# Softmax parts combined by the ratio of their sums, and five reorderings in one engine's instruction order each

### Which function is being tuned?

```python
def _diff_attn_block(q, qpos, k, v, kpos, slopes, lam):
    s = jnp.einsum('bqhcd,bkhcd->bhcqk', q, k) * (HEAD_DIM ** -0.5)
    s = s - slopes[None, :, None, None, None] * dist      # masked where dist < 0
    p = jax.nn.softmax(s, axis=-1)
    a = p[:, :, 0] - lam * p[:, :, 1]
    return jnp.einsum('bhqk,bkhe->bqhe', a, v)

def _layer(...):
    z = _rmsnorm(x, norm1_g) @ w_in                        # u | q | k | v
    pool_out = _pool_mix(u_ext, ...)
    o = _diff_attention(q, k_all, v_all, ...)
    o = _rmsnorm(o, subln_g) * (1.0 - lambda_init)
    h = x + jnp.concatenate([pool_out, o], axis=-1) @ w_out
    h = h + _moe(_rmsnorm(h, norm2_g))                     # router, top 4 of 32, clamped SwiGLU experts
    return h

y_prompt, y_sample = _rmsnorm(hp, normf_g), _rmsnorm(hs, normf_g)
```

### What does the change do?

- The two softmax parts were each scaled by their reciprocal sum and then combined (two passes over the row). Now `p1 - lambda (s1/s2) p2` is made in one pass; the factor 1/s1 is left for the norm of the output row, where it scales the squares and the final factor. The squares of the four prompt tiles are summed by ACT, head by head, in place of one square by ACT and one sum by DVE.
- DVE copies the first half of the transposed keys out before it makes the `lo` parts of chunks 8 and 9, and the second half before chunk 10.
- In the router stage DVE makes the normed rows of tile 2 after the gates of tile 0 and not before the `lo` part of the last attention rows; the residuals, routers and gate exponentials are interleaved otherwise.
- The bias products of tiles 3 and 4 move ahead of the first expert's chunks; the row halves of the first two experts are made earlier and later in their engines' order, and one index product stands two chunks later in the first expert's turn.
- ACT takes up the square root's table before the final loop.

```diff
@@ -173,6 +173,7 @@
         sel_w1 = sb("sel_w1", [P, P], F32R)
         cst = sb("cst", [P, NCONST])
         st = sb("stats", [P, 64])
+        rsum = sb("reciprocal_sums", [P, 2 * H * 2])
         psc = sb("psc", [P, 4])
         pt = sb("pt", [1, NB * PAGES], I32)
         top = sb("top", [P, 8])
@@ -773,7 +774,14 @@
                     act_e.wait_ge(s_vd, i - 3)
                 if i:
                     act_e.wait_ge(s_os, i)
-                act_e.activation(o_sq, ps[:, 6 + i % 2, :], ACT.Square).then_inc(s_o2, 1)
+                if i < 4:
+                    for h in range(H):
+                        r = 2 * (H * (i % 2) + h)
+                        e = act_e.activation(o_sq[:, P * h:P * h + P], ps[:, 6 + i % 2, P * h:P * h + P], ACT.Square,
+                                             scale=rsum[:, r:r + 1], accum_out=st[:, 28 + h:29 + h])
+                    e.then_inc(s_os, 1)
+                else:
+                    act_e.activation(o_sq, ps[:, 6 + i % 2, :], ACT.Square).then_inc(s_o2, 1)
 
             def o_root(i, n):
                 act_e.wait_ge(s_os, i + 1)
@@ -883,15 +891,15 @@
             h2_out(1)
             o_hi(5)
             gate_exp(0)
+            gate_exp(1)
             h2_out(2)
-            gate_exp(1)
+            gate_exp(2)
             h2_out(3)
-            gate_exp(2)
             act_e.activation(st[:, 60:61], eps, ACT.Sqrt)
             norm2_sums(4)
             act_e.activation(st[:, 61:62], eps, ACT.Exp)
+            gate_exp(3)
             h2_out(4)
-            gate_exp(3)
             gate_exp(4)
 
             def expert_hi(ck, j):
@@ -940,11 +948,11 @@
             act_e.activation(st[:, 62:63], eps, ACT.Gelu_apprx_sigmoid)
             for j in range(RING, W1C):
                 expert_hi(start, j)
-                if j == 6:
-                    rows_hi(1, s_xt, s_xh, x_hi)
             head = Chunks(PRO + W1C, 0)
-            for j in range(3):
-                expert_hi(head, j)
+            expert_hi(head, 0)
+            rows_hi(1, s_xt, s_xh, x_hi)
+            expert_hi(head, 1)
+            expert_hi(head, 2)
             gated(0, 0, W1C)
             gated(0, 1, W1C)
             expert_hi(head, 3)
@@ -993,6 +1001,7 @@
 
             further_blocks(act_e, further)
 
+            act_e.activation(st[:, 58:59], eps, ACT.Sqrt)
             for p, t in enumerate(FINAL):
                 n = TILES[t][1]
                 act_e.wait_ge(s_fy[t], 16)
@@ -1066,11 +1075,13 @@
                     last = v.tensor_copy(k_t[:, 2 * hp + hh, 512:544], ps[:, 2 * hh + 1, 0:32])
                 last.then_inc(s_kte, 1)
 
-            for g in range(RING + 1, 10):
+            for g in range(RING + 1, 8):
                 pro_lo(g)
             k_out(0)
+            pro_lo(8)
+            pro_lo(9)
+            k_out(1)
             pro_lo(10)
-            k_out(1)
             pro_lo(11)
 
             for g in range(4):
@@ -1083,14 +1094,18 @@
 
             def o_squares(i):
 
-                v.wait_ge(s_o2, i + 1)
-                if i > 0:
-                    v.wait_ge(s_on, i)
+                v.wait_ge(s_o2, i - 3)
+                v.wait_ge(s_on, i)
                 v.tensor_reduce(st[:, 28:32], o_sq.rearrange("p (h c) -> p h c", c=P), AX, ALU.add).then_inc(s_os, 1)
 
             def o_recip(i):
                 v.wait_ge(s_or, i + 1)
-                v.reciprocal(st[:, 28:32], st[:, 28:32]).then_inc(s_oc, 1)
+                if i < 4:
+                    link(v.reciprocal(st[:, 28:32], st[:, 28:32]))
+                    firsts = rsum.rearrange("p (n c) -> p c n", c=2)[:, 0, H * (i % 2):H * (i % 2) + H]
+                    v.tensor_tensor(st[:, 28:32], st[:, 28:32], firsts, ALU.mult).then_inc(s_oc, 1)
+                else:
+                    v.reciprocal(st[:, 28:32], st[:, 28:32]).then_inc(s_oc, 1)
 
             def o_lo(i):
                 v.wait_ge(s_oh_, i + 1)
@@ -1120,13 +1135,14 @@
                 nk = P * (i // 4 + 1)
                 p2 = 2 * (i % 2)
                 v.wait_ge(s_e, i + 1)
-                link(v.reciprocal(st[:, 24 + p2:26 + p2], st[:, 24 + p2:26 + p2]))
-                link(v.tensor_tensor(st[:, 25 + p2:26 + p2], st[:, 25 + p2:26 + p2], neglam, ALU.mult))
+                r = 2 * (i % (2 * H))
+                link(v.reciprocal(rsum[:, r:r + 2], st[:, 24 + p2:26 + p2]))
+                link(v.scalar_tensor_tensor(out=st[:, 24 + p2:25 + p2], in0=st[:, 24 + p2:25 + p2], scalar=neglam, in1=rsum[:, r + 1:r + 2],
+                                            op0=ALU.mult, op1=ALU.mult))
                 if i >= 2:
                     v.wait_ge(s_atr, i - 1)
-                link(v.tensor_scalar(aa[:, i % 2, 0:nk], pr[:, p2, 0:nk], st[:, 24 + p2:25 + p2], None, ALU.mult))
-                v.scalar_tensor_tensor(out=aa[:, i % 2, 0:nk], in0=pr[:, p2 + 1, 0:nk], scalar=st[:, 25 + p2:26 + p2],
-                                       in1=aa[:, i % 2, 0:nk], op0=ALU.mult, op1=ALU.add).then_inc(s_a, 1)
+                v.scalar_tensor_tensor(out=aa[:, i % 2, 0:nk], in0=pr[:, p2 + 1, 0:nk], scalar=st[:, 24 + p2:25 + p2],
+                                       in1=pr[:, p2, 0:nk], op0=ALU.mult, op1=ALU.add).then_inc(s_a, 1)
                 v.wait_ge(s_a, i + 1)
 
             def sample_queries():
@@ -1146,8 +1162,6 @@
             for i in range(16):
                 if i + 1 < 16:
                     bias_max(i + 1)
-                if i % 4 == 2 and i >= 6:
-                    o_squares(i // 4 - 1)
                 if i % 4 == 3 and i >= 7:
                     o_recip(i // 4 - 1)
                 weights(i)
@@ -1164,7 +1178,6 @@
             sample_queries()
             o_lo(2)
             page_t(0)
-            o_squares(3)
             page_t(1)
             o_recip(3)
             page_t(2)
@@ -1265,15 +1278,16 @@
             norm2(1)
             residual(3, (3,))
             o_lo(4)
-            norm2(2)
             o_lo(5)
             choose(0)
             residual(4, (0,))
-            norm2(3)
+            norm2(2)
             choose(1)
             residual(4, (1,))
+            norm2(3)
+            residual(4, (2,))
             choose(2)
-            residual(4, (2, 3))
+            residual(4, (3,))
             norm2(4)
             choose(3)
             choose(4)
@@ -1351,20 +1365,20 @@
             w2_bias(0)
             w2_bias(1)
             w2_bias(2)
+            w2_bias(3)
+            rows_lo(0, s_xh, s_xl, first_lo, first_hi)
             expert_lo(start, 1)
-            rows_lo(0, s_xh, s_xl, first_lo, first_hi)
             expert_lo(start, 2)
             expert_lo(start, 3)
             indices(1, 1, base + 1)
-            w2_bias(3)
             w2_bias(4)
             for j in range(RING, W1C):
                 expert_lo(start, j)
-                if j == 6:
-                    rows_lo(1, s_xh, s_xl, x_lo, x_hi)
             head = Chunks(PRO + W1C, 0)
-            for j in range(3):
-                expert_lo(head, j)
+            expert_lo(head, 0)
+            rows_lo(1, s_xh, s_xl, x_lo, x_hi)
+            expert_lo(head, 1)
+            expert_lo(head, 2)
             gating(0, W1C)
             expert_lo(head, 3)
             indices(2, 2, base + 2)
@@ -1373,7 +1387,7 @@
                 ck = Chunks(PRO + W1C, n)
                 for j in range(j0, W1C - 1):
                     expert_lo(ck, j)
-                    if j == 4:
+                    if j == (5 if isinstance(n, int) else 4):
                         indices(n + 3, n + 3, n + (base + 3))
                 rows_lo(n, s_ah, s_al, act_lo, act_hi, 4)
                 for j in range(W1C - 1, PER - 1):
@@ -1672,10 +1686,10 @@
             router(0)
             out_product(4, (0,))
             router(1)
+            out_product(4, (1,))
             h2_transposes(2)
-            out_product(4, (1,))
+            out_product(4, (2,))
             router(2)
-            out_product(4, (2,))
             h2_transposes(3)
             out_product(4, (3,))
             router(3)
@@ -1762,9 +1776,12 @@
             pe.wait_ge(s_gtl, 1)
             for t in range(3):
                 w2_bias(t)
+            pe.wait_ge(s_w2a, 1)
+            w2_bias(3)
             pe.wait_ge(s_ixe, 1)
             x_transposes(0, 1)
-            pe.wait_ge(s_w2a, 3)
+            pe.wait_ge(s_w2a, 4)
+            w2_bias(4)
             start = Chunks(PRO, 0)
             for j in range(W1C):
                 if j == 6:
@@ -1773,17 +1790,12 @@
                 w1(start, j, 0, 1, 1, (first_hi, first_lo))
                 if j == 0:
                     index_product(1)
-                if j == 1:
-                    w2_bias(3)
-                if j == 2:
-                    pe.wait_ge(s_w2a, 4)
-                    w2_bias(4)
             pe.wait_ge(s_w2a, NT)
 
             def body(n):
                 ck = Chunks(PRO + W1C, n)
                 for j in range(W1C):
-                    if j == 2:
```

(1 more changed line is left out.)

### What did one profiled run look like?

The page is one execution under the profiler, slowest core; times in us unless marked ns, Lnnn a source line. Parts: engine busy times, 40 slices in busy tenths (PEclk is TensorE's granted clock), DMA queues, the critical chain, the costliest instruction groups (busy, mean ns, idle before and its releaser), DMA issues.

```text
span 1560.6 us, 23621 instructions
## 1 busy us (share of the span) xinstructions
PE 1461.7 (94%) x7924; PEld 1242.1 (80%) x7925; DVE 1206.5 (77%) x1051; ACT 1010.6 (65%) x907; POOL 499.2 (32%) x437
## 2 busy tenths in 40 slices
PE   6999679878899999999999999999999999999993
PEld 6998358876688888888888888888888888888872
DVE  4313873266698998999898889998999888989992
ACT  4423662244477777777777777777777777777772
POOL 1100000013443334333444443334333444433310
PEclk9999789978899999999999999999999999999996
DMA  8433216527799999999999999999999999999975
GB/s 238 128 110 110 81 51 240 206 101 296 274 354 370 369 367 376 369 367 372 372 379 375 377 378 375 365 368 376 369 362 370 386 371 384 373 375 369 361 281 155
DMA packets 94256, 479.84 MB, mean 307 GB/s; under 512 B 12730, under 2 KB 25546, under 8 KB 44993
## 3 DMA queue, kind: packets, MB, share of 16 engines
q1 hardware_dynamic: 81689, 443.10, 73.7%
q0 software_dynamic: 12528, 36.22, 8.9%
HBM read 461.87 MB, written 26.49 MB: 313 GB/s over the span
## 4 chain that ended last, share of the span: by engine, by line
PE 86%; DVE 6%; DMA 3%; ACT 2%; issue 1%; SPq 1%; POOL 0%; POOLq 0%; DVEq 0%; ACTq 0%
PE ps L1728 66%; PE ps L1436 9%; PE ps L1707 4%; PE ps L1733 2%; DVE lo L1017 2%; PE ps L1701 1%; PE ps L1562 1%; DVE arena L1112 1%; ACT hi L681 1%; DMA arena<-h_rows,idx 1%; DVE stats L1116 1%; PE ps L1612 1%; DMA h_rows<-raw 1%; DMA raw<-cache_v 1%; DMA raw<-w_in 1%
## 5 line engine op out<-in xcount | busy, mean ns | idle before, releaser
L1017 DVE TENSOR_TENSOR lo<-raw,hi 128x2048 fp32r<-128x2048 f32 x268 | 612.4, 2295 | 152.9 <-ACT hi L681 150.8
L681 ACT ACTIVATE hi<-raw 128x2048 fp32r<-128x2048 f32 x268 | 508.9, 1914 | 98.7 <-PE ps L1728 90.9
L1728 PE MATMUL ps<-hi,t_hi 128*128 128x512 f32 x1536 | 442.6, 397 | 11.4 <-DVE lo L1017 3.4
L1728 PE MATMUL ps<-lo,t_hi 128*128 128x512 f32 x1536 | 435.7, 392 | 0.0
L1728 PE MATMUL ps<-hi,t_lo 128*128 128x512 f32 x1536 | 433.8, 391 | 0.0
L1728 PEld LDWEIGHTS ps<-lo,t_hi 128*128 128x128 f32 x1536 | 291.2, 190 | 62.4
L1728 PEld LDWEIGHTS ps<-hi,t_hi 128*128 128x128 f32 x1536 | 285.6, 190 | 68.3 <-issue 8.0
L1728 PEld LDWEIGHTS ps<-hi,t_lo 128*128 128x128 f32 x1536 | 290.1, 189 | 60.7
L1017 DVE TENSOR_TENSOR lo<-arena,hi 128x2048 fp32r<-128x2048 f32 x128 | 293.1, 2290 | 36.2 <-ACT hi L681 36.1
L681 ACT ACTIVATE hi<-arena 128x2048 fp32r<-128x2048 f32 x128 | 245.5, 1918 | 50.4 <-PE ps L1728 50.4
L606 POOL TENSOR_SCALAR t_hi<-cst,rank_c 128x128 fp32r<-128x128 f32 x165 | 216.7, 1327 | 0.0
(11 more groups left out here) (237 smaller groups left out, 1223.8 us busy)
## 6 DMA issues: line engine op xcount, KB each, us to landing
raw<-w SPq DMA_DIRECT2D x256, 1024.0 KB, 7.5
arena<-w SPq DMA_DIRECT2D x128, 1024.0 KB, 8.0
raw<-w_in SPq DMA_DIRECT2D x8, 1024.0 KB, 7.5
raw<-cache_k SPq DMA_DIRECT2D x32, 256.0 KB, 4.9
raw<-cache_v SPq DMA_DIRECT2D x32, 256.0 KB, 5.6
raw<-w_out SPq DMA_DIRECT2D x4, 1024.0 KB, 4.9
raw<-x_prompt SPq DMA_DIRECT2D x4, 512.0 KB, 3.8
arena<-x_prompt POOLq DMA_DIRECT2D x4, 512.0 KB, 5.6
```

The source lines that it names most:

```text
L681: act_e.activation(hi[:, slot, :], raw_at(slot_raw), ACT.Copy).then_inc(s_hi, 1)
L1017: v.tensor_tensor(lo[:, slot, :], raw_at(slot_raw), hi[:, slot, :].bitcast(F32), ALU.subtract).then_inc(s_lo, 1)
L1728: last = pe.matmul(ps[:, base_bank + b, :], lhs[l][:, row, :], r[:, ck.slot(j), at:at + 512], start=first_k and kk == 0 and q == 0, stop=l ...
```

### How long did it take before?

| what | value |
|---|---|
| median of 3 runs (lowest, highest) | 1559.9 us (1558.47, 1563.64) |
| profiled execution, its span | 1562.38 us, 1560.6 us |
| busy in the span: PE, DVE, ACT | 94%, 77%, 65% |
| one turn of the expert loop, from the chain (487.92 to 523.85 us) | 35.93 us |
| exponentials of the last prompt step (ACT) | from 212.61 us |
| one exponential of 128 columns, its sum's read, next one's start | 0.39 us, 0.19 us, 0.45 us after the first |
| one exponential of 512 columns | 0.72 us |

### What happened to the run time?

Run time went down by 1.3%.

The changed kernel takes 1539.34 us (median of 4, 1536.18 to 1542.72) where the kernel before took 1561.03 us in the same comparison; the ratio is 0.9866 with a 95% interval of 0.9836 to 0.9896, so some 21 us less (21.7 us between the two medians). The profiled execution took 1536.63 us, its span is 1534.8 us, 25.8 us less than the span before.

A forecast was written before the change was run, and what follows sets the result against it. The prediction took the expert loop as bound by PE and untouched, so only what stands before it and the last microseconds could shorten: 6 + 4 + 7 + 2 + 4 + 1.3 = 24 us off, likeliest 1536 us, range 1529 to 1546 us.

The forecast's parts named there:

- Router stage: Stage behind the attention: PE's 4.94 us wait for the last attention rows goes, products behind run at full clock; 7 us off.
- the residuals that no longer stand behind a gate: Router stage: residuals freed from waiting behind a gate, counted within the 7 us off, with no size of its own.
- Keys: Between PE's product runs, 120.16 to 128.84 us: earlier key copies leave only some 2.5 us of transposes; 6 us off.
- Attention: Attention: a pass of 6.6 us and three sums of 2.0 us leave DVE, half eaten by ACT; 4 us off.
- ACT paces the steps that carry a norm: Attention, from the second tile on: four squares with sums, about 1.9 us each, make ACT the limit, eating half the saving.
- First experts: First experts: two bias products move into PE's idle time, 2 us; shorter waits give 4 of 7.65 us.
- weight chunks: First experts: weight chunks must arrive faster once waits shrink, so only 4 of 7.65 us were counted.
- The two waits that the forecast named: First experts: PE waits of 2.60 and 5.05 us, laid to a row half and an index product standing too early.
- End: End of the kernel: the table load of 1.28 us moves into a wait; 1.3 us off.
- The way to the other side: ACT paces all attention, savings lost to stores and loads: 1562 us; chances 0.03 within 0.3%, 0.02 slower by over 0.3%.

### Why was the prediction right in its total, and which terms it had wrong?

- **Result.** Forecast were 24 us off, 1536 us in a range of 1529 to 1546; measured are 1539.34 us and a ratio of 0.9866 (0.9836 to 0.9896), which is 21 to 22 us off. The main cause is that PE waits less for VectorE ahead of the expert loop, and that less of its work falls into the low clock behind such waits. By the stretches of the two traces this gave 7.5 us in the router stage and 6.0 us at the keys, where VectorE's instructions stood in the wrong order, 2.6 us in the attention, where VectorE has a pass less, and 3.1 us in the first experts. The loop is untouched.
- **Router stage (forecast 7 us, measured 7.5).** Right, with its mechanism: PE waited for the last attention rows, which VectorE held behind the normed rows of tile 2, and these for a store (6.91 us of VectorE's idle time in the kernel before). With the normed rows of tile 2 alone put back ahead of the last attention rows' `lo` part, the stage took 37.83 us against 30.52, PE was idle for 5.34 us, and the 24 products behind took 5.05 us against 2.9: 7.3 us by one move. In the kernel before, the granted clock was 0.50 over these products, behind 4.94 us of idle time; in the changed kernel it is 1.00. The forecast also credited the residuals that no longer stand behind a gate; together with the rest of the interleaving they gave 0.2 us.
- **Keys (forecast 6 us, measured 6.0).** The size was right and its parts were not, so that it came out is in part luck. The forecast took the whole time between two pieces of the chain of waits, 120.16 to 128.84 us, for idle time and transposes. But the first piece holds 96 of the chunk's 120 products; the other 24 ran until 123.0 us while the chain followed ACT and VectorE, and PE was idle for 3.21 us only. With the key copies put back alone, PE was idle for 3.21 us; the transposes and the next chunk, at the lower clock after it, cost another 1.2 and 1.4 us. The forecast had left the clock out and had counted products as waiting, and the two errors made up for each other.
- **Attention (forecast 4 us, measured 2.6 us in the pair of traces).** The forecast was 8.6 us of VectorE's work gone and half of it eaten, because "ACT paces the steps that carry a norm". Against 58.59 us before, the five traces of the changed code save 2.6 to 5.8 us, which is around the forecast, but the traces don't bear out that step. VectorE's wait for the exponentials was 1.4 us before and is 1.5 us after. With the squares summed on VectorE again the attention took 52.67 us, with squares and sums on ACT 52.76 to 53.39 us in three other traces. What grew is VectorE's wait for PE's scores, from 1.0 to 2.8 us, and the length goes with PE's granted clock: the changed code took 56.0 us in two traces, at a mean clock of 0.76 over the stage, and 52.8 to 53.4 us in three, at 0.81. Of the 3.2 us between the changed kernel's trace and one of the short ones, 2.4 us lie in the last 24 transposes and products, at a granted clock of 0.51 in place of 1.00. With both passes back the attention took 58.97 us, at a mean clock of 0.74; against 56.0 us at 0.76 the pass is worth about 3 us. Two things stay open: why the clock falls in some traces and not in others, and whether the squares' place has a part in it, as the kernel with the sums on VectorE took 1533.68 us, 5.7 us less than the changed one, of which its trace shows 3.3 us in the attention.
- **First experts (forecast 6 us with the bias products, measured 3.1).** Here the forecast missed a new wait. It named weight chunks as what would hold back the gain; it was the second gather. Its instruction on GpSimd took 12.19 us, while VectorE ran five two-input instructions back to back, and PE stood idle for 10.41 us. The two waits that the forecast named did go or shrink (2.60 us gone, 5.05 us down to 1.20). With VectorE waiting 1.08 us until GpSimd was through, the instruction took 1.12 us, the stretch fell from 70.49 to 58.07 us and the kernel to 1526.56 us (ratio 0.9792). The Trainium skill, in "SBUF — State Buffer", section "Who interferes with whom", states that a VectorE instruction with two SBUF inputs contends with a GpSimd instruction that reads SBUF; this trace agrees, with 12.19 against 1.12 us for a gather that takes its row numbers from SBUF. The same section infers that `tensor_tensor` doesn't hold up the writing of descriptors; for this gather the measurement says that it does hold up the instruction as a whole, and which part of it, the reading of the row numbers or the writing, was not separated. Why the new order exposes it: the bias products now come early, and with them went a wait of 3.38 us of VectorE in which the gather used to be issued (with the old order of the first experts alone put back, the instruction took 1.12 us, and the stretch 73.00 us).
- **End (forecast 1.3 us, measured 0.7).** The table load moved into a wait as forecast, and the first root comes 1.18 us after its squares started, where it came 2.46 us after. The closing stretch is only 0.65 us shorter, less than the 1.28 us of the load; it varied between 22.4 and 23.6 us in the seven traces with this edit and was 23.98 us in the one without, so its size can't be told from chance.
- **The way to the other side.** The forecast's rival was that ACT paces all of the attention and that the savings are lost to stores and loads behind them. Neither was seen: the normed rows, the keys, the two passes (with the sums) and the first experts, each put back with the other edits kept, made their own stretch longer, and the medians rose as well (ratios 0.9907, 0.9912, 0.9891 and 0.9887 against 0.9866). Only the keys' interval (0.9896 to 0.9929) lies clear of the changed kernel's (up to 0.9896); for the others the stretches decide.
- **Not the change.** 5.1 of the 25.8 us between the two profiled executions lie in stretches that the edits don't shorten (106.90 to 104.43 and 1120.71 to 1118.12 us). The forecast is 2 to 3 us too high, about what the first experts fell short by (3.1 us in place of 6).

### What carries over to other kernels?

Sort a long in-order program by what each wait stands behind: one instruction that waits for a slow store, ahead of one that PE needs, cost 4.9 us of idle time, and the products behind it took 5.5 us in place of 2.9 at the low clock. When gaps on VectorE are closed, look at what GpSimd used to issue in them: a gather beside a run of two-input VectorE instructions waited here for the end of the run, and a wait of 1.1 us on VectorE brought back 12.4 us. And read an idle time from the engine's own timeline, not from the distance of two pieces of the chain.

### What did the runs show of the hardware that was not expected?

- A gather's instruction on GpSimd took 12.19 to 12.20 us in all five traces in which VectorE ran its five 128x2048 `tensor_tensor` instructions beside it, and 1.12 us in the two in which VectorE waited. It ended 1.0 us after VectorE's run each time. Its first gather took 2.85 us in the kernel before, beside one such instruction, and ended 1.0 us after that one.
- The same attention code took 56.0 us in two traces and 52.8 to 53.4 us in three. In the first two PE was granted 1.2 GHz for 27.3 us of the stage, in the others for 20.5 us, and 2.4 GHz for the rest.
- In the router stage 24 products of 256 columns took 5.49 and 5.05 us right after 4.94 and 5.34 us of idle time, and 2.9 to 3.1 us otherwise.
